# Another order for the own products' transfers and the mixers' steps, and 40 idle products, in a hybrid decoder block on eight cores

## The diff under test

It does five things. The DMA queue brings the own weight blocks in another order: blocks NKEY + 3 to NKEY + 5 ahead of the tables and of w1, NKEY + 7 ahead of the second load of stored keys and values. The halo rows (4 transfers of 512 KB) are no longer loaded and squared; their scales are picked from those of the full tiles with a small table. The squares, sums and root of the queries, and the queries' scaling, come earlier in the streams of ScalarE, VectorE and GpSimd. The list of the mixers is written out as a string, one letter for a step of a stream. And `BUSY` now has numbers: 8, 6, 4 and 6 idle products of 512 columns ahead of four waits of TensorE and 2 ahead of each of the eight rows, 40 in all.

```diff
             for n in range(NC):
                 load_x(n + 1)
-                load_rows(2 * n + 2)
-                load_rows(2 * n + 3)
+                if n < NC - 1:
+                    load_rows(2 * n + 2)
+                    load_rows(2 * n + 3)
...
             load_w(NKEY + 1)
             load_x(NC + 1)
-            load_rows(2 * NC + 2)
-            load_rows(2 * NC + 3)
-
+            load_w(NKEY + 3)
+            load_w(NKEY + 4)
             for i in range(OWN_TILES):
...
+            load_w(NKEY + 5)
             windows.load_weights(sp, a)
-            load_w(NKEY + 3)
-            load_w(NKEY + 4)
...
             sp.wait_ge(x_lo_done, 2 * NX)
-            sp.wait_ge(squared, 2 * NX)
+            sp.wait_ge(squared, 2 * NC)
             sp.wait_ge(state_used, PREFIX_TILES)
-            load_w(NKEY + 5)
             windows.load_kv(sp, a, kv_scratch, 0)
             load_w(NKEY + 6)
+            load_w(NKEY + 7)
             windows.load_kv(sp, a, kv_scratch, 1)
-            load_w(NKEY + 7)
...
@@ GpSimd
-            root(NC + 1)
             w_low(NKEY + 3)
             w_low(NKEY + 4)
+            w_low(NKEY + 5)
             key_root(NC, WH)
-            w_low(NKEY + 5)
-            w_low(NKEY + 6)
             pool.wait_ge(q_summed_up, 1)
             link(nc.gpsimd.tensor_scalar(q_mean[:, :], q_ssq[:, :], 1.0 / HEAD, EPS, ALU.mult, ALU.add))
             nc.gpsimd.tensor_tensor(q_rstd[:, :], q_mean[:, :], neg_half[:, :], ALU.pow).then_inc(q_powered, 1)
+            w_low(NKEY + 6)
             w_low(NKEY + 7)
...
@@ ScalarE
             take_own(taken[1])
+            act.wait_ge(own_read["act"], 2)
+            nc.scalar.activation(q_sq..., kept.z_own[...], ACT.Square).then_inc(q_squared, 1)
             w_high(NKEY + 4)
...
             w_high(NKEY + 7)
...
-            nc.scalar.activation(q_sq..., kept.z_own[...], ACT.Square).then_inc(q_squared, 1)
...
@@ VectorE
             w_low(NKEY + 3)
+            dve.wait_ge(q_squared, 1)
+            nc.vector.tensor_reduce(q_ssq[:, :], q_sq, AX_X, ALU.add).then_inc(q_summed_up, 1)
...
             take_conv(convs[1])
-            dve.wait_ge(q_squared, 1)
-            nc.vector.tensor_reduce(q_ssq[:, :], q_sq, AX_X, ALU.add).then_inc(q_summed_up, 1)
-            w_low(NKEY + 7)
-            take_conv(convs[2])
...
@@ the mixers
-BUSY = {"second": 0, "pack": 0, "keys": 0, "select": 0, "row": 0}
+BUSY = {"second": 8, "pack": 6, "keys": 4, "select": 6, "row": 2}
+ORDER = (
+    "qqkqqggkgmkgmgmkkgkggkmggkmkmggmamagkgmakkggmgmcwggcgswbgvAp",
+    "mscwvpAAclsmmtwvommsmdpvphbDBBdmbdhhmBMMmMMhMMltMehMeMDMoeMh",
+    "MDEMMMltMEhMMMhSMEMSShMMSVMSMVVMMMSVSMMVlMSMVMVMSSoVMSMMVMgV",
+    "SMMVMSSMMSVMSMSMVMMVMVMMVVLLMtSTTOSSVSSOVSVSVVVSSVSSVSSVSVSV",
+    "SnVVVSVoVLTVLOTO")
...
-        sliding = pair[:12] + merge(pair[12:], rows[2] + rows[3]) + merge(windows[2], windows[3])
-        batch = self.compressed()
-        self.steps += merge(batch[:-4] + self.selected_maxima(0), sliding) + batch[-4:]
...
+        streams = {letter: iter(steps) for letter, steps in self.streams().items()}
+        self.steps = [next(streams[letter]) for letter in "".join(ORDER)]
...
+            "q": [("queries", 0, piece) for piece in QUERIES],
+            "k": [("compress", 0, piece) for piece in COMPRESSION],
+            "g": self.prep(0) + self.prep(1),
+            "h": [("choose", 0)] + [(kind, u) for u in U for kind in ("select", "selected")],
+            "m": sum([self.window_row(u) for u in U], []),
+            **{letter: [("scores", u, WIN, j) ...] for u, letter in enumerate("abde")},
+            **{letter: [("values", u, WIN, j) ...] for u, letter in enumerate("ABDE")},
+            "M": sum([self.selected_maxima(u) for u in U], []),
+            "S": [("scores", g, BOTH, tile) ...],  "V": [("values", g, BOTH, tile) ...],
...
```

More of the change, by code:

```diff
@@ L71, in own_rows, with halo_tiles @@
     return np.concatenate([np.arange(t * P, (t + 1) * P) for t in own_tiles(core)])
+def halo_tiles(core):
+    return [max(t - HALO_TILES + n, 0) for t in own_tiles(core) for n in range(HALO_TILES)]
 def tiles_in_order(core):
@@ L205, in projection_phase @@
         KH = OWN_TILES * GROUPS
+        PICKS = 2 * HALO_TILES
+        at = BANK // 2
+        halo_pick = spare[:, at:at + PICKS * 2 * NC].rearrange("p (h t) -> p h t", h=PICKS)
         k_raw = m.sb("k_raw", [P, KH, HEAD])
@@ L262, in projection_phase @@
         scales_read = m.sem("scales_read")
+        halo_scaled = m.sem("halo_scaled")
         kv_sum = m.sem("kv_sum")
@@ L409, in _ @@
             sp.dma_start(kept.conv_flag[:, :], a["conv_flag"]).then_inc(consts_in, 16)
+            sp.dma_start(spare[:, at:at + PICKS * 2 * NC], a["halo_pick"][0].partition_broadcast(P))\
+                .then_inc(consts_in, 16)
             sp.dma_start(kept.which[:, :], a["which"]).then_inc(which_in, 16)
-            sp.dma_start(raw_masks, a["masks"]).then_inc(masks_in, 16)
             for n in range(NC):
                 load_x(n + 1)
-                load_rows(2 * n + 2)
-                load_rows(2 * n + 3)
+                if n < NC - 1:
+                    load_rows(2 * n + 2)
+                    load_rows(2 * n + 3)
+                if n == 1:
+                    sp.dma_start(raw_masks, a["masks"]).then_inc(masks_in, 16)
                 for t in range(2 * n, min(2 * n + 2, PREFIX_TILES)):
                     load_rot(t)
-                if n in (2, 3):
-                    sp.wait_ge((masks_set, rows_set)[n - 2], 1)
-                    sp.dma_start(raw_rows, a["block_rows"][:, (n - 2) * RP:(n - 1) * RP]).then_inc(rows_in, 16)
+                if n in (3, 4):
+                    sp.wait_ge((masks_set, rows_set)[n - 3], 1)
+                    sp.dma_start(raw_rows, a["block_rows"][:, (n - 3) * RP:(n - 2) * RP]).then_inc(rows_in, 16)
                 if n >= 1:
@@ L517, in _ @@
             for n in range(NC):
-                root(n + 1)
-                if n == OWN_STEP:
+                if n < OWN_STEP:
+                    root(n + 1)
+                else:
                     w_low(NKEY)
@@ L538, in _ @@
             pool.wait_ge(rotated, PREFIX_TILES)
+            pool.wait_ge(k_turned, NC + 1)
             for i in range(OWN_TILES):
@@ L633, in _ @@
             square(1)
-            act.wait_ge(consts_in, 16 * 4)
+            act.wait_ge(consts_in, 16 * 5)
             nc.scalar.copy(gate_hi[:, :, :], gate_raw[:, :, :]).then_inc(gate_split, 1)
@@ L640, in _ @@
                 x_high(n + 1)
-                if n == 1:
+                if n == 2:
                     act.wait_ge(masks_in, 16)
                     nc.scalar.copy(kept.masks[:, :], raw_masks).then_inc(masks_set, 1)
-                if n in (3, 4):
-                    act.wait_ge(rows_in, 16 * (n - 2))
+                if n in (4, 5):
+                    act.wait_ge(rows_in, 16 * (n - 3))
                     for g in range(GROUPS):
-                        copy = nc.scalar.copy(kept.ka_s[BLOCK_ROWS:BLOCK_ROWS + NBLKS, g, (n - 3) * RP:(n - 2) * RP],
+                        copy = nc.scalar.copy(kept.ka_s[BLOCK_ROWS:BLOCK_ROWS + NBLKS, g, (n - 4) * RP:(n - 3) * RP],
                                               raw_rows)
@@ L651, in _ @@
                     key_high(n - 1)
-                square(2 * n + 2)
-                if n == OWN_STEP:
+                if n < OWN_STEP:
+                    square(2 * n + 2)
+                else:
                     w_high(NKEY)
@@ L657, in _ @@
                 take_ret(2 * n)
-                square(2 * n + 3)
+                if n < OWN_STEP:
+                    square(2 * n + 3)
                 if n == OWN_STEP:
@@ L668, in _ @@
             key_copies(OWN_STEP)
-            square(2 * NC + 2)
-            square(2 * NC + 3)
             taken = [f for f in range(len(FILLS)) if FILLS[f][2] == "act"]
@@ L674, in _ @@
             take_own(taken[1])
+            act.wait_ge(own_read["act"], 2)
+            nc.scalar.activation(q_sq.rearrange("p (t h) d -> p t (h d)", t=OWN_TILES),
+                                 kept.z_own[:, :, Z_NQ:Z_NQ + NSA_HEADS * HEAD], ACT.Square).then_inc(q_squared, 1)
             w_high(NKEY + 4)
@@ L677, in _ @@
             act.wait_ge(k_normed, NC + 1)
+            act.wait_ge(q_summed_up, 1)
             nc.scalar.copy(kw_pack[:, :, HEAD:].bitcast(F32R), kw_normed).then_inc(k_high, 1)
             take_own(taken[2])
+            act.wait_ge(tables_in, 16 * (2 * OWN_TILES + 2))
+            nc.scalar.mul(kept.q_gains[:, :], kept.q_gains[:, :], HEAD ** -0.5).then_inc(q_gains_set, 1)
             w_high(NKEY + 6)
@@ L689, in _ @@
                 nc.scalar.copy(ka[0:HEAD], view[HEAD:])
[L690 to L693, removed]
             act.wait_ge(own_read["act"], 4)
@@ L796, in take_halo_scales, with scale_halo @@
                 dve.wait_ge(scales_read, i + 1)
+            def scale_halo():
+                dve.wait_ge(rstd_done, NC)
```

(82 more changed lines are left out.)

## What the kernel has to compute

```python
h = rms_norm(x, norm_mix);  z = h @ w_in           # 2048 x 1024 @ 1024 x 3096
y_ret  = retention(r_q, r_k, r_v, r_g)             # 4 heads of 64, chunks of 128, decayed state
y_conv = c_b * conv3(c_c * c_h)                    # depthwise, causal, width 3
y_nsa  = g0 * compressed + g1 * selected + g2 * window   # 8 heads, 2 key groups
#   compressed: k and v of 32 tokens, flat @ w1 -> silu -> @ w2; its probabilities give
#   sel_idx = top_k(importance + forced blocks, 8); selected: softmax over these 8 blocks of 64
x = x + concat(y_ret, y_conv, y_nsa) @ w_out
x = x + relu(rms_norm(x) @ w_up) ** 2 @ w_down     # 1024 -> 4096 -> 1024
```

## Baseline

| | before |
|---|---|
| time, median of 3 runs (lowest to highest) | 695.11 us (694.21 to 696.93) |
| the profiled execution: its own time | 692.35 us |
| its span, slowest core (core 3) | 690.6 us |
| spans of the eight cores | 680.3 to 690.6 us |
| TensorE busy | 627.9 us, 91% |
| VectorE, ScalarE, GpSimd busy | 321.2, 254.3, 216.1 us |
| a product of 512 columns in the output phase, mean | 0.39 us |

### Its profile

The page is one execution under the profiler, slowest core; times in us unless marked ns, Lnnn a source line. Parts: engine busy times, 40 slices in busy tenths (PEclk is TensorE's granted clock), DMA queues, the critical chain, the costliest instruction groups (busy, mean ns, idle before and its releaser), DMA issues. The chain is left out here.

```text
span 690.6 us, 9229 instructions; the slowest of 8 cores (680.3 to 690.6 us)
## 1 busy us (share of the span) xinstructions
PE 627.9 (91%) x3697; PEld 526.9 (76%) x3697; DVE 321.2 (47%) x534; ACT 254.3 (37%) x400; POOL 216.1 (31%) x191
## 2 busy tenths in 40 slices
PE   8898999999999969278997689997989999999997
PEld 5796998998998969266765445454888989899996
DVE  4363642543463544432624765716757253434322
ACT  4561352443242533403143123255363343434320
POOL 0653462354145243380210000000125435252531
PEclk9999999999999989767679689999999999999999
DMA  7944404331624379006000000002827555546311
GB/s 206 284 132 144 125 30 153 115 104 73 237 89 147 101 206 238 13 21 240 4 1 0 1 1 0 0 1 67 291 109 264 186 183 183 189 176 200 111 56 62
DMA packets 28412, 81.94 MB, mean 119 GB/s; under 512 B 3730, under 2 KB 10898, under 8 KB 26322
## 3 DMA queue, kind: packets, MB, share of 16 engines
q1 hardware_dynamic: 28370, 81.35, 37.2%
HBM read 78.20 MB, written 3.15 MB: 118 GB/s over the span
## 5 line engine op out<-in xcount | busy, mean ns | idle before, releaser
L2166 POOL TENSOR_TENSOR out_down_lo<-lasting_down_raw,out_down_hi 128x2048 fp32r<-128x2048 f32 x17 | 79.0, 4649 | 246.9 <-ACT out_down_hi L2216 246.9
L2342 PE MATMUL out_up<-out_x2T_hi,out_up_hi 128*128 128x256 f32 x256 | 72.4, 283 | 1.9 <-DVE out_x2T_lo L2285 1.9
L2342 PE MATMUL out_up<-out_x2T_hi,out_up_lo 128*128 128x256 f32 x256 | 72.4, 283 | 0.0
L2342 PE MATMUL out_up<-out_x2T_lo,out_up_hi 128*128 128x256 f32 x256 | 72.4, 283 | 0.0
L912 PE MATMUL proj_ks<-proj_w_head_hi,proj_xT_hi 128*128 128x256 f32 x192 | 56.0, 292 | 8.4 <-issue 5.2
L713 DVE SCALAR_TENSOR_TENSOR proj_xT_lo<-proj_x_raw,proj_gain,proj_xT_hi 128x256 fp32r<-128x256 f32 x80 | 48.2, 670 | 26.2 <-ACT proj_xT_hi L570 26.2
L912 PE MATMUL proj_ks<-proj_w_head_lo,proj_xT_hi 128*128 128x256 f32 x192 | 55.7, 290 | 0.0
L912 PE MATMUL proj_ks<-proj_w_head_hi,proj_xT_lo 128*128 128x256 f32 x192 | 55.6, 289 | 0.0
L2216 ACT CAST out_down_hi<-lasting_down_raw 128x2048 fp32r<-128x2048 f32 x20 | 38.1, 1906 | 44.5 <-PE out_acc L2324 38.2
L912 PE MATMUL proj_ret<-kept_w_tail_hi,proj_xT_hi 128*128 128x512 f32 x128 | 51.5, 402 | 0.0
L2342 PEld LDWEIGHTS out_up<-out_x2T_hi,out_up_hi 128*128 128x128 f32 x256 | 49.1, 192 | 2.6 <-issue 2.1
(11 more groups left out here) (386 smaller groups left out, 1549.8 us busy)
## 6 DMA issues: line engine op xcount, KB each, us to landing
lasting_up_raw<-in_w_up_blocks SPq DMA_DIRECT2D x16, 1024.0 KB, 5.1
lasting_down_raw<-in_w_down SPq DMA_DIRECT2D x16, 1024.0 KB, 4.9
proj_x_raw<-in_x_chunks SPq DMA_DIRECT2D x20, 512.0 KB, 7.0
proj_x_nat<-in_x_rows SPq DMA_DIRECT2D x20, 512.0 KB, 4.6
proj_w_raw<-in_w_blocks SPq DMA_DIRECT2D x12, 512.0 KB, 7.7
proj_w_late<-in_w_blocks SPq DMA_DIRECT2D x8, 512.0 KB, 11.3
lasting_down_raw<-in_w_out SPq DMA_DIRECT2D x4, 1024.0 KB, 6.3
kept_w_early<-in_w_blocks SPq DMA_DIRECT2D x4, 512.0 KB, 12.7
```

Of the source, the lines that this page charges most:

```text
L2166: return sub(dn_lo[:, d % 2, :, :], dn_raw[:, d % 2, :, :], dn_hi[:, d % 2, :, :].bitcast(F32), ALU.subtract)
L2342: mm = nc.tensor.matmul(up_ps[n % 2][:, j * T:(j + 1) * T], w[:, n % 2, k, cols], h[:, k, :], start=k == 0 and i == 0, stop=k == KT - 1 an ...
```

## Measured

The kernel now needs 7.5% less time.

| | before | after |
|---|---|---|
| time, median (lowest to highest) | 696.02 us (694.21 to 698.07) | 643.17 us (639.98 to 648.42) |
| ratio after to before | | 0.9247, 95% interval 0.918 to 0.9315 |
| the profiled execution: its own time, its span | 692.35, 690.6 us | 648.42, 646.6 us |
| mixers phase starts, mean of 8 cores | 298.0 us | 280.3 us |
| mixers phase lasts, mean of 8 cores (range) | 171.9 us (169.8 to 175.9) | 140.6 us (138.9 to 144.9) |

The start of the mixers phase is TensorE's first product on the stored keys (tile cmp_kvT), its end TensorE's first transpose of the output phase. The kernel became 52.9 us faster. Of the 50.4 us by which the mean core shortened in the profiled executions, 31.3 us lie in the mixers phase, 17.7 us in the projection phase, 1.3 us behind them. The changed kernel's profiled execution was its slowest of four; the others took 640.0 to 643.3 us.

A forecast was written before the change was run, and what follows sets the result against it. The prediction took TensorE as busiest engine, with its waits on other engines, standing still or at 1.2 GHz, deciding. It summed 695 - 18 (projection phase) - 11 (mixers) = 666 us, output phase unchanged, range 653 to 681 us.

The forecast's parts named there:

- The projection phase, forecast 18 us: Own products and turning of own queries and keys: the mixers phase opens near 288 us, 18 us saved.
- the chain of the queries' sums and root: Projection phase: GpSimd and VectorE did this query work before the last block's low half, so TensorE waited 12.68 us.
- The other named cause, the queue: Projection phase: a weight block late in the queue cost TensorE 5.19 us; blocks ahead of tables and stored keys remove it.
- The expected new wait of 3 us for the seventh own block: Projection phase: with transfers near their limit, a new wait of about 3 us for block NKEY + 6.
- The mixers, forecast 11 us: Mixers phase: overlapping steps and idle products win back 14 us, less about 3 us of idle products: 11 us net.
- should win back about a third: Mixers phase: overlapping steps and idle products recover about a third, 14 us, of clock losses and idle time, some 20 each.
- The idle products, forecast as a cost of 3 us: Mixers phase: some of the 40 products (at most 16 us) outlast their waits, costing about 3 us.
- The way to end slower: VectorE's in-order queue holds TensorE, 40 products add 16 us, transfers save only 5 us: about 706 us; chance slower 0.04.

## Looking back

### Why the prediction was wrong

The kernel took 643.2 us, where 666 us had been forecast with a range down to 653 us. The direction held, and the gain of 52.9 us was nearly twice the 29 us expected.

**Main cause of the outcome.** The order of the mixers' steps. With the new order and no idle products the mixers phase lasted 134.2 us on cores 0 to 3, against 170.4 us with the old order and otherwise the same kernel: 36 us less. The idle products then gave 7 us of it back (141.4 us in the changed kernel). Nearly all of the rest came from the projection phase.

**The projection phase, forecast 18 us: right in size, in part by luck.** The forecast had the mixers start near 288 us on core 3, and they started at 286.9 us (306.1 before), 19.3 us earlier; on the mean core it was 17.7 us. It also said that GpSimd would start to turn the own queries near 274 us, which it did at 274.06 us. It had named the chain of the queries' sums and root ahead of the last weight block's low half as the cause of the 12.7 us wait for that block. This was shown for a part: with this work late again the wait came back with 3.6 to 5.3 us on cores 0 to 3, not with 11.2 to 12.7 us, and the mixers started at 285.2 us, 8.6 us later than in three kernels with it early. The other named cause, the queue, gave little, so the sum came out right for reasons that the forecast had only in part.

**The new places of the weight blocks, forecast as the other cause: not borne out.** With the blocks at their old places in the queue, and the four transfers still gone, the mixers started 2.2 to 4.0 us later, no more than kernels with equal projection phases differ. The expected new wait of 3 us for the seventh own block did not come either; TensorE waited 1.0 us for the eighth and last. Of the 22.4 us by which the mixers of cores 0 to 3 started earlier with the new projection phase and the old list, the query work has 8.6 and the queue 2 to 4; some 10 us stay open. They may lie with the squares and loads of the halo rows, with the loads of the masks and block rows, which the change also moved later, or with the queue and the query work together; none of these was put back.

**The mixers, forecast 11 us: this step failed.** It estimated some 20 us of idle time and 20 us lost to the lower clock, and said that overlapping steps and idle products "should win back about a third". The estimate of the losses was good, and the third was the mistake: it had nothing from a row behind it. On cores 0 to 3 the order alone took some 16 of 21 us of idle time away, and 20 us of busy time with the same products, as the mean clock went from 0.83 to 0.95. The two losses are not separate here: lower clock stood behind a wait. With VectorE's choice of blocks moved next to the step that needs it, the phase got 5.9 to 7.4 us longer for a wait of 3.4 us, and 12 us behind that wait ran at a clock of 0.50 to 0.62. An order that removes such a wait gets both parts back. That this one wait stands for the others is argued and not shown; they were not put back one by one. The page TensorE: Matmul & The Clock Gate of the Trainium skill, Part 1, says that "the default state is throttled, and activity releases the throttle". The trace agrees, with a clock of 1.00 before that wait and 0.50 behind it.

**The idle products, forecast as a cost of 3 us: right in sign, under half its size.** The forecast counted them as part of the gain, less 3 us for those that outlast their waits. Measured, they were a net loss of 7 us in the new order. In the old order, which has waits to fill, they lifted the clock from 0.83 to 0.87 on core 0, and on cores 0 to 3 the phase stayed the same, 170.4 us without and 171.0 us with them.

**The way to end slower** (the long list makes VectorE hold TensorE, 16 us of idle products on the path) did not happen. In the new list TensorE never waited over 1 us for VectorE in the mixers phase on core 3.

### What to carry to other kernels

Price a wait of TensorE with what follows it: here 3.4 us of waiting cost 5.9 to 7.4 us. Where several dependent chains and much independent work share one in-order list, put the independent steps between a chain's issue and its use, and do not price the gain at an assumed share of the losses: here it was 36 us where a third of the losses had been forecast as 14. Try idle products only against the order that will be used: here they were plain cost once real work lay in the waits.

### What the runs showed of the hardware

With equal instructions, the mean granted clock of the mixers phase on core 0 was 0.83 in the old order and 0.94 in the new one, so the clock was an outcome of the order and no property of the phase. That idle products kept TensorE busy did not ensure that they paid: eight of them, run at a clock of 0.50, held the engine for over 3 us ahead of a product that had not had to wait at all.
